# Prompt attention in three steps a round, each behind a whole projection tile, with larger first loads and a reordered last round

## The chip, the cores and the metric

The kernel runs on one core of one Trainium2 chip. The metric is device time in microseconds of one execution; the kernel before takes 373.02 us (median of 3 runs, 372.99 to 373.15). The engines are TensorE (PE, with its weight loads shown apart as PEld), VectorE (DVE), ScalarE (ACT), GpSimd (POOL) and SyncE (SP). SP and ACT each issue transfers on a queue of their own (q1 and q10 in the profile).

## The reference, cut to what matters

One step of a hybrid decoder layer, in float32, for a prompt of 512 tokens and 8 sequences of 8 sample tokens that have a cache of 2048 positions:

```python
proj = einsum(x, w_in)                      # (tokens, 1024) x (1024, 4096)
q, k, v, g_att, gb, gc, hh, g_conv = split(proj, 8)
# attention: three causal (window, dilation) branches, (128,1) (512,4) (2048,16),
# merged by their softmax denominators; prompt on itself, samples on cache + new
att = o_att * silu(g_att)
u = gc * hh;  y = conv3(u);  z = gb * y * silu(g_conv)
out = einsum(concat(att, z), w_out)
y = LayerNorm(2**0.25 * x + out) * ln_g + ln_b
# also returned: new K and V caches (the old ones moved by 8 positions), conv state
```

The three branches fold into one softmax with a mask of log counts, added before the exponential.

## The kernel before, in words

All 576 tokens are processed together. Every float32 product is made of three passes, `hi*hi + lo*hi + hi*lo`, where ACT casts a weight tile to its high part (`split_hi`, line 448) and DVE subtracts (`split_lo`, line 754). `w_in` comes in 32 tiles of 128 columns. `project(tile, h)` computes one tile for one half of the tokens (288 columns): 24 matmuls (lines 1099 to 1101) into bank `pj_a` (h = 0) or `pj_b` (h = 1). I call one such call a half.

After the first three tiles (v, q, k of head pair 0) there are four rounds, one for each head pair. A round projects the tiles C, H, B, G_CONV, the next pair's V, the gate, the next pair's Q and K (the last round has only C, H, B, G_CONV and the gate), and between the halves TensorE does the attention of this pair:

- Prompt: for query tiles u = 0 to 3, with 4, 3, 2 and 1 key blocks, `prompt_scores` (line 1170, bank `px`), on DVE `mask_prompt` and `norm_prompt`, on ACT `exp_prompt`; then `prompt_turn` (transposes, line 1187, bank `pt`), `move_prompt` on ACT (line 552), and `prompt_values` (line 1200, bank `po`).
- Samples: `sample_scores` in four pieces (lines 1221, 1227, bank `sc`), a softmax, `sample_turn` (line 1241), `sample_values` in ten pieces (lines 1257, 1264, `sc` again).

The order on each engine is written out by hand (`pe_round`, `pe_last_round`, `act_round`, `dve_round` and so on); engines run strictly in that order and wait on semaphores. The weight tiles have two slots, so `split_hi(tile)` waits for the second half of tile - 2, and `load_w(tile)` on SP waits for `split_lo(tile - 2)`. `copy_next` on ACT issues one of 60 copies of the caches from memory to memory; they are independent of the computation but share the 16 DMA engines with SP's loads.

In the last round the output weights `wo` arrive in 8 pieces into space that the attention has left; each is cast by ACT (`split_wo`, line 598) and subtracted by DVE (`split_wo_lo`, pieces 0 to 3, line 892) or POOL (pieces 4 to 7, line 431). `gate_half(i, gate, h)` on DVE is add, reciprocal (line 853), one or two products and the product with the projection, which frees the bank (line 869). `split_mix_first_lo` and `split_mix_lo` prepare the mixed features. After the last half comes the output product: 5 token tiles, the first in four parts (conv rows for both column halves, then attention rows for both), each piece of `wo` giving three matmuls (lines 1421 to 1423); then the LayerNorm of each tile on DVE.

Of the kernel before, what the change touches and what calls it, by code (L numbers as in the profile page):

```python
# [48 lines left out]
X_CHUNKS = ((0, 0, 1), (0, 1, 2), (0, 2, 4), (0, 4, 6), (0, 6, 8), (1, 0, 2), (1, 2, 4), (1, 4, 8))  # L49
W_CHUNKS = 5  # L50
# [29 lines left out]
def layer_step(nc, d):  # L80

    with ExitStack() as ctx:
# [50 lines left out]
        x_res = sb("x_res", [P, 2 * D_MODEL])  # L133
# [12 lines left out]
        res_in = [sem("res_in0"), sem("res_in1")]  # L146
# [44 lines left out]
        def two_tiles(weights, k0, k1):  # L191

            return weights[:, :].rearrange("p (s n) -> p s n", s=2)[:, :, k0 * P:k1 * P]
# [9 lines left out]
        negmax_pr, sum_pr, inv_pr = stat[:, 0:2], stat[:, 2:4], stat[:, 4:6]  # L203
# [26 lines left out]

        def out_banks(t):
            return (px[0], px[1]) if t % 2 == 0 else (pt[1], po)
# [16 lines left out]
        def _(sp):  # L249
            def load_w(tile):  # L250
# [3 lines left out]
                             d["w_tiles"][tile * P:(tile + 1) * P, :]).then_inc(w_in[slot], 16)  # L254
# [107 lines left out]
            sp.wait_ge(pr_pv, QT * NPAIR)  # L362
# [16 lines left out]
            for t in range(QT + 1):  # L379
                rows = P if t != SAMPLE_AT else NS  # L380
                if t >= 2:
                    sp.wait_ge(r_done, 2 * (t - 1))
                sp.dma_start(x_res[0:rows, t % 2 * 1024:(t % 2 + 1) * 1024],
                             d["x_rows"][y_rows(t), :]).then_inc(res_in[t % 2], 16)
                if t >= 1:
                    sp.wait_ge(ln_done, t)
                    rows = P if t - 1 != SAMPLE_AT else NS
                    sp.dma_start(d["y"][y_rows(t - 1), :], y_t[0:rows, (t - 1) % 2 * 1024:((t - 1) % 2 + 1) * 1024])\
                        .then_inc(y_out[(t - 1) % 2], 16)
# [8 lines left out]
        def _(pool):  # L398
# [29 lines left out]
            for n in range(NHP, KT):  # L428
# [10 lines left out]
        def _(act):  # L439
# [16 lines left out]
            def split_first(n):  # L456
                h, k0, k1 = X_CHUNKS[n]
                act.wait_ge(w_first_in[n], 16)
                nc.scalar.copy(two_tiles(w_hi, k0, k1), two_tiles(w_raw, k0, k1)).then_inc(w_hi_done, 1)
# [48 lines left out]
            def rows_v(i):  # L508
                act.wait_ge(vt_done, i + 1)
                if i:  # L510
                    act.wait_ge(pr_pv, QT * i)
# [14 lines left out]

            split_x(5)
            split_x(6)
            stage_v(0)
            split_x(7)  # L530
# [11 lines left out]
            def exp_prompt(i, u):  # L542
# [998 lines left out]
```

## Time and profile before

| what | value |
|---|---|
| median of 3 runs | 373.02 us |
| the profiled execution | 373.99 us, of which its span is 372.2 us |
| PE busy | 356.4 us (96%), 3266 matmuls |
| DVE, ACT, POOL busy | 202.6, 119.0, 20.4 us |
| DMA | 141.06 MB, mean 379 GB/s |
| first tiles; rounds 0 to 3; output product; rest | 0 to 29.5; 29.5 to 103.7, 178.3, 252.8, 312.4; to 364.9; to 372.2 us |

The span is what the trace covers; 1.8 us of the profiled execution lie outside it. A busy PE does not mean that each matmul runs at its best spacing, since matmuls overlap; the spacing of their starts is what counts. In the list of waits an engine's idle time is put down to the instruction that ended it.

### The profile page before, as it was taken

To read this page: it belongs to the slowest core of one execution; us is meant where nothing else is said; L and a number is where in the kernel's file an instruction comes from. 1 tells how busy PE (TensorE), PEld (TensorE's weight loads), DVE (VectorE), ACT (ScalarE), POOL (GpSimd) and SP (SyncE) were. 2 spreads that over 40 slices of the span, in tenths; PEclk is the share of its full clock that TensorE was granted. 3 is DMA by queue.
4 is the path that set the end of the run, shared out by engine and by line. 5 is a ranking of instruction groups with operands and counts; after the bars stand their busy time and mean duration, and the time that the engine had idled before them with its cause. 6 is when DMAs were issued, how large, how long until landed. Compare 5 with 4: busy or idle time off the path is not lost.

```text
span 372.2 us, 7719 instructions
## 1 busy us (share of the span) xinstructions
PE 356.4 (96%) x3266; PEld 313.2 (84%) x3266; DVE 202.6 (54%) x379; ACT 119.0 (32%) x242; POOL 20.4 (5%) x32
## 2 busy tenths in 40 slices
PE   6899999999999999999999999999999979999992
PEld 5799888899998888999988889998778968888781
DVE  3634436864134648641346486413437889394864
ACT  4633413442134324421443244214343653220000
POOL 0000000000100000001000000010000055200000
PEclk9999999999999999999999999999999998999997
DMA  7999999999999995999999999999999999999961
GB/s 214 404 417 422 424 415 417 411 396 415 403 418 417 419 364 201 364 407 404 400 418 408 421 410 386 422 421 395 417 416 417 414 414 316 377 343 375 368 235 56
DMA packets 36196, 141.06 MB, mean 379 GB/s; under 512 B 3521, under 2 KB 5441, under 8 KB 34113
## 3 DMA queue, kind: packets, MB, share of 16 engines
q1 hardware_dynamic: 19698, 73.20, 49.7%
q10 hardware_dynamic: 16464, 67.37, 46.5%
q8 instruction: 26, 0.43, 0.4%
q14 instruction: 8, 0.07, 0.0%
HBM read 135.80 MB, written 71.86 MB: 558 GB/s over the span
## 4 chain that ended last, share of the span: by engine, by line
PE 86%; DMA 6%; DVE 3%; ACT 2%; SPq 1%; issue 0%; ACTq 0%; DVEq 0%
PE pj_b L1099 10%; PE pj_a L1099 10%; PE pj_b L1101 8%; PE pj_b L1100 8%; PE pj_a L1100 8%; PE pj_a L1101 8%; PE sc L1221 5%; PE sc L1257 5%; DMA wo_raw<-in_w_out 4%; PE px L1421 3%; PE px L1423 3%; PE px L1422 3%; PE po L1200 3%; PE px L1170 3%; PE pt L1187 2%; DMA k_buf<-in_xT 2%
## 5 line engine op out<-in xcount | busy, mean ns | idle before, releaser
L1099 PE MATMUL pj_a<-x_hi,w_hi 128*128 128x288 f32 x256 | 79.3, 310 | 3.3 <-DVE x_lo L761 3.3
L1099 PE MATMUL pj_b<-x_hi,w_hi 128*128 128x288 f32 x256 | 79.2, 309 | 2.6 <-DVE mix L869 2.6
L1100 PE MATMUL pj_b<-x_lo,w_hi 128*128 128x288 f32 x256 | 76.2, 298 | 0.0
L1101 PE MATMUL pj_b<-x_hi,w_lo 128*128 128x288 f32 x256 | 76.0, 297 | 0.0
L1100 PE MATMUL pj_a<-x_lo,w_hi 128*128 128x288 f32 x256 | 75.6, 295 | 0.0
L1101 PE MATMUL pj_a<-x_hi,w_lo 128*128 128x288 f32 x256 | 75.3, 294 | 0.0
L1099 PEld LDWEIGHTS pj_a<-x_hi,w_hi 128*128 128x128 f32 x256 | 48.1, 188 | 12.1 <-issue 8.5
L1099 PEld LDWEIGHTS pj_b<-x_hi,w_hi 128*128 128x128 f32 x256 | 48.6, 190 | 6.7 <-DVE mix L869 2.8
L448 ACT CAST w_hi<-w_raw 128x1024 fp32r<-128x1024 f32 x30 | 31.4, 1046 | 56.9 <-PE pj_b L1101 42.0
L754 DVE TENSOR_TENSOR w_lo<-w_raw,w_hi 128x1024 fp32r<-128x1024 f32 x30 | 36.7, 1222 | 22.9 <-ACT w_hi L448 22.9
L1100 PEld LDWEIGHTS pj_b<-x_lo,w_hi 128*128 128x128 f32 x256 | 48.8, 191 | 0.0
L1101 PEld LDWEIGHTS pj_b<-x_hi,w_lo 128*128 128x128 f32 x256 | 48.8, 191 | 0.0
L1100 PEld LDWEIGHTS pj_a<-x_lo,w_hi 128*128 128x128 f32 x256 | 48.2, 188 | 0.1
L1101 PEld LDWEIGHTS pj_a<-x_hi,w_lo 128*128 128x128 f32 x256 | 48.2, 188 | 0.0
L853 DVE RECIPROCAL rg<-rg 128x288 f32<-128x288 f32 x16 | 31.2, 1953 | 0.6
L818 DVE CUSTOM_DVE_ANT_0 p_pr<-px,mask_pr 128x512 f32<-128x512 f32 (+3 forms) x32 | 14.4, 487 | 19.6 <-PE px L1170 19.6
L546 ACT ACTIVATE p_pr<-p_pr,stat 128x512 f32<-128x512 f32 (+3 forms) x32 | 17.7, 556 | 22.3 <-DVE stat L818 22.3
L1257 PE MATMUL sc<-v_buf,pt_s 128*32 128x128 f32 x640 | 21.4, 275 | 0.0
L1221 PE MATMUL sc<-k_buf,q_bd 128*32 128x320 f32 x256 | 20.5, 438 | 0.0
L552 ACT COPY pt_pr<-pt 128x512 f32<-128x512 f32 (+3 forms) x32 | 12.0, 429 | 23.5 <-PE pt L1187 23.5
L1257 PEld LDWEIGHTS sc<-v_buf,pt_s 128*32 128x32 f32 x640 | 16.3, 109 | 3.3 <-issue 3.3
L1421 PE MATMUL px<-wo,x_hi 128*128 128x512 f32 x40 | 15.8, 396 | 0.0
(143 smaller groups left out, 440.5 us busy)
## 6 DMA issues: line engine op xcount, KB each, us to landing
k_buf<-in_k_used SPq DMA_DIRECT2D x16, 1280.0 KB, 12.8
v_buf<-in_v_used SPq DMA_DIRECT2D x40, 512.0 KB, 17.2
out_k_used_out<-in_k_used ACTq DMA_DIRECT2D x16, 1280.0 KB, 13.7
out_v_used_out<-in_v_used ACTq DMA_DIRECT2D x20, 1024.0 KB, 13.9
w_raw<-in_w_tiles SPq DMA_DIRECT2D x30, 512.0 KB, 10.9
out_k_rest_out<-in_k_rest ACTq DMA_DIRECT2D x12, 1024.0 KB, 11.3
out_v_rest_out<-in_v_rest ACTq DMA_DIRECT2D x12, 1024.0 KB, 11.2
wo_raw<-in_w_out SPq DMA_DIRECT2D x8, 512.0 KB, 17.3
```

The source lines that it names most:

```text
L448: nc.scalar.copy(w_hi[:, c], w_raw[:, c]).then_inc(w_hi_done, 1)
L546: nc.scalar.activation(p, p, ACT.Exp, bias=negmax_pr[:, e:e + 1], scale=-1.0, accum_out=sum_pr[:, e:e + 1]).then_inc(pr_exp, 1)
L552: nc.scalar.copy(pt_pr[:, e * SEQ:e * SEQ + width(u)], pt[e][:, 0:width(u)]).then_inc(pr_moved, 1)
L754: nc.vector.tensor_tensor(w_lo[:, c], w_raw[:, c], w_hi[:, c].bitcast(F32), ALU.subtract)\
L818: nc.vector.tensor_tensor_reduce(out=p_pr[:, e * SEQ:e * SEQ + w], in0=px[e][:, 0:w], in1=mask_pr[:, SEQ - w:], scale=-SCALE, scalar=BIG, ...
L853: nc.vector.reciprocal(rg[:, c], rg[:, c]).then_inc(g_step, 1)
L1099: nc.tensor.matmul(out, w_hi[:, w], x_hi[:, c], start=(k == 0), stop=False)
L1100: nc.tensor.matmul(out, w_hi[:, w], x_lo[:, c], start=False, stop=False)
L1101: return nc.tensor.matmul(out, w_lo[:, w], x_hi[:, c], start=False, stop=(k == KT - 1))
L1221: last = nc.tensor.matmul(sc[r * 32:r * 32 + 32, 0:K_COLS], q, k_buf[:, k0:k0 + K_COLS], start=(b == 0), stop=(b == 1 and not ends), skip_ ...
L1257: last = nc.tensor.matmul(sc[r * 32:r * 32 + 32, b * P:(b + 1) * P], pt_s[:, t * P + r * 32:t * P + r * 32 + 32], v_buf[:, v0:v0 + P], sta ...
L1421: nc.tensor.matmul(out, m_hi, wo[:, hi], start=(n == 0), stop=False)
```

## The change

The three places below belong to the diff that follows them. `project(...)` rows are L1099 to L1101 before and L1116 to L1118 after.

TensorE in round 1, between the H halves. Before, the turn (`pt`) and the next scores (`px`) stand between the two halves of H:

```order
L1101 MATMUL pj_a<-x_hi,w_lo 128x288
L1187 MATMUL pt<-ident,p_pr 128x128 x8
L1170 MATMUL px<-qk 128x128 x6
L1099 MATMUL pj_b<-x_hi,w_hi 128x288
L1100 MATMUL pj_b<-x_lo,w_hi 128x288
```

After, both halves of H are done, and the sample scores (`sc`) follow in the same place:

```order
L1118 MATMUL pj_b<-x_hi,w_lo 128x288
L1206 MATMUL pt<-ident,p_pr 128x128 x8
L1188 MATMUL px<-qk 128x128 x6
L1240 MATMUL sc<-k_buf,q_bd 32x320 x8
L1116 MATMUL pj_a<-x_hi,w_hi 128x288
```

The same is done behind B, G_CONV and V; query tiles 2 and 3 share one step; the sample values, before two at a time after each half, come in groups of 4, 3 and 3 behind the gate, Q and K.

ACT in round 0, from the exponential of step 0. Before, the cast of tile G_CONV (the second `w_hi`) stands behind the next exponential (128x384):

```order
L546 ACTIVATE p_pr,stat<-p_pr,stat 128x512 x2
L558 COPY gcs<-pj_b 128x288
L448 CAST w_hi<-w_raw 128x1024
L474 DMA out_v_rest_out<-in_v_rest 16x16x1024
L552 COPY pt_pr<-pt 128x512 x2
L546 ACTIVATE p_pr,stat<-p_pr,stat 128x384 x2
L448 CAST w_hi<-w_raw 128x1024
```

After, it stands ahead of the move of step 0 (`pt_pr`) and of that exponential:

```order
L561 ACTIVATE p_pr,stat<-p_pr,stat 128x512 x2
L574 COPY gcs<-pj_b 128x288
L461 CAST w_hi<-w_raw 128x1024
L487 DMA out_v_rest_out<-in_v_rest 16x16x1024
L461 CAST w_hi<-w_raw 128x1024
L567 COPY pt_pr<-pt 128x512 x2
L561 ACTIVATE p_pr,stat<-p_pr,stat 128x384 x2
```

That cast waits for the tile's load, in both orders.

DVE in the last round, from the gates on. Before, four pieces of `wo` (`wo_raw`) stand ahead of the second conv gate (the row L858 and what follows):

```order
L892 TENSOR_TENSOR wo<-wo_raw,wo 128x1024 x2
L851 TENSOR_SCALAR rg<-rg 128x288
L853 RECIPROCAL rg<-rg 128x288
L856 TENSOR_TENSOR rg<-rg,y_pad 128x288
L869 TENSOR_TENSOR mix<-pj_a,rg 128x288
L892 TENSOR_TENSOR wo<-wo_raw,wo 128x1024 x2
L851 TENSOR_SCALAR rg<-rg 128x288
L853 RECIPROCAL rg<-rg 128x288
L858 TENSOR_TENSOR rg<-rg,y_pad 128x224
```

After, the end of that list, from the last gate on: two pieces of `wo`, before POOL's, are DVE's and come last, behind the split of the attention rows (`x_lo`):

```order
L911 TENSOR_TENSOR wo<-wo_raw,wo 128x1024
L870 TENSOR_SCALAR rg<-rg 128x288
L872 RECIPROCAL rg<-rg 128x288
L885 TENSOR_TENSOR rg<-rg,o_pr 128x224
L888 TENSOR_TENSOR mix<-pj_b,rg 128x288
L923 TENSOR_TENSOR x_lo<-mix,x_hi 128x4x128
L911 TENSOR_TENSOR wo<-wo_raw,wo 128x1024 x2
```

Pieces 0 and 1 now stand between the two conv gates, 2 and 3 around the first attention gate. POOL keeps pieces 6 and 7.

The diff, cut to its core:

```diff
+STEPS = ((0,), (1,), (2, 3))
-X_CHUNKS = ((0, 0, 1), (0, 1, 2), (0, 2, 4), (0, 4, 6), (0, 6, 8), (1, 0, 2), (1, 2, 4), (1, 4, 8))
-W_CHUNKS = 5
+X_CHUNKS = ((0, 0, 2), (0, 2, 4), (0, 4, 6), (0, 6, 8), (1, 0, 4), (1, 4, 8))
+W_CHUNKS = 4
-        x_res = sb("x_res", [P, 2 * D_MODEL])
+        x_res = sb("x_res", [P, (QT + 1) * D_MODEL])
...
-                    sp.dma_start(two_tiles(w_raw, k0, k1), d["w_tiles"][0:2 * P, k0 * P:k1 * P]
-                                 .rearrange("(s p) n -> p s n", s=2)).then_inc(w_first_in[n], 16)
+                    c = slice(2 * k0 * P, 2 * k1 * P)
+                    sp.dma_start(w_raw[:, c], d["w_first"][:, c]).then_inc(w_first_in[n], 16)
...
             for t in range(QT + 1):
-                if t >= 2:
-                    sp.wait_ge(r_done, 2 * (t - 1))
-                sp.dma_start(x_res[0:rows, t % 2 * 1024:(t % 2 + 1) * 1024],
-                             d["x_rows"][y_rows(t), :]).then_inc(res_in[t % 2], 16)
...
+                sp.dma_start(x_res[0:rows, t * 1024:(t + 1) * 1024], d["x_rows"][y_rows(t), :]).then_inc(res_in[t], 16)
+            for t in range(QT):
+                sp.wait_ge(ln_done, t + 1)
...
-            for n in range(NHP, KT):
+            for n in range(KT - 2, KT):
                 pool.wait_ge(wo_hi_done, n + 1)
...
             def act_round(i):
+                split_hi(t0 + 3)
                 move_prompt(i, 0)
...
                 exp_prompt(i, 1)
-                split_hi(t0 + 3)
+                copy_next()
+                split_hi(t0 + 4)
+                copy_next()
+                if i == 1:
+                    copy_next()
                 move_prompt(i, 1)
...
             def act_last_round(i):
...
                 exp_gate(t0 + G_CONV, 1)
                 split_mix_first()
                 copy_next()
+                split_wo(3)
+                exp_gate(gate_tile(i), 0)
+                copy_next()
                 split_wo(4)
                 split_wo(5)
-                copy_next()
-                exp_gate(gate_tile(i), 0)
+                exp_gate(gate_tile(i), 1)
+                split_mix(1)
                 copy_next()
                 split_wo(6)
                 split_wo(7)
...
             def pe_last_round(i):
...
                 prompt_scores(i, 1)
+                sample_scores(i, 1)
                 prompt_values(i, 0)
-                sample_scores(i, 1)
                 project(t0 + H, 0)
...
                 prompt_scores(i, 2)
+                sample_scores(i, 2)
                 prompt_values(i, 1)
-                sample_scores(i, 2)
                 project(t0 + H, 1)
                 prompt_turn(i, 2)
-                prompt_scores(i, 3)
-                prompt_values(i, 2)
                 sample_scores(i, 3)
```

Two copies move from the last round into round 1. `w_first` holds the first two weight tiles laid out by chunks, so that each partition's piece of a chunk is 2 KB in one run.

## Rows read from the trace of the kernel before

**Rows 1.** The page: TensorE's total, and the first projection line with its idle time.
```profile
PE 356.4 (96%) x3266; PEld 313.2 (84%) x3266; DVE 202.6 (54%) x379; ACT 119.0 (32%) x242; POOL 20.4 (5%) x32
...
L1099 PE MATMUL pj_a<-x_hi,w_hi 128*128 128x288 f32 x256 | 79.3, 310 | 3.3 <-DVE x_lo L761 3.3
```

**Rows 2.** Waits: engine and line, releaser: us in total, times, longest.
```profile
PE po L1200 <- ACT pt_pr L552: 1.5, 2, 0.9
```

**Rows 3.** Timeline of TensorE: start, length, instruction, [idle before and its releaser].
```profile
26.31 0.30 PE L1099 MATMUL pj_b<-x_hi,w_hi 128*128 128x288 f32 x1
...
29.51 0.30 PE L1099 MATMUL pj_a<-x_hi,w_hi 128*128 128x288 f32 x1
...
305.01 0.40 PE L1099 MATMUL pj_b<-x_hi,w_hi 128*128 128x288 f32 x1 [2.56 <-DVE mix L869]
```

**Rows 4.** Stretches: length; busy PE, PEld, DVE, ACT, POOL; clock; DMA share; GB/s.
```profile
5.00:10.00 5.00, 2.88 (x18) 2.50 (x17) 2.35 (x5) 1.98 (x4) 0.00 (x0) 1.00 0.99 311
...
145.00:150.00 5.00, 5.00 (x40) 5.00 (x39) 4.11 (x10) 2.13 (x5) 0.00 (x0) 1.00 0.28 103
...
178.30:252.80 74.50, 74.50 (x762) 66.77 (x758) 37.54 (x78) 23.93 (x52) 2.28 (x5) 1.00 1.01 411
...
307.50:310.00 2.50, 2.50 (x16) 2.34 (x18) 2.47 (x2) 1.04 (x1) 2.38 (x2) 0.57 1.04 310
```

**Rows 5.** Chain that ended last, round 1 on: start, time on the chain, group.
```profile
117.38 0.87 PE px L1170 x12
118.25 0.33 PE pj_b L1099
...
121.64 1.02 PE po L1200 x16
...
137.81 0.42 PE px L1170 x4
...
150.44 0.37 PE po L1200 x4
...
251.32 1.01 PE sc L1257 x32
...
309.98 1.88 PE sc L1257 x64
...
313.10 0.23 PE px L1423
```

**Rows 6.** Timeline of DVE, round 1: mask and norm of step 1, a tap.
```profile
118.30 0.56 DVE L818 CUSTOM_DVE_ANT_0 p_pr<-px,mask_pr 128x384 f32<-128x384 f32 x1 [1.29 <-PE px L1170]
...
120.44 0.75 DVE L830 TENSOR_SCALAR p_pr<-p_pr,stat 128x384 f32<-128x384 f32 x2
...
125.13 0.82 DVE L886 SCALAR_TENSOR_TENSOR y_pad<-u_pad,conv_w,y_pad 128x592 f32<-128x592 f32 x1
```

**Rows 7.** Timelines of SP and ACT: load and cast of round 0's G_CONV tile.
```profile
32.46 0.33 SPq L253 DMA_DIRECT2D w_raw<-in_w_tiles  x1
...
52.37 1.05 ACT L448 CAST w_hi<-w_raw 128x1024 fp32r<-128x1024 f32 x1 [6.71 <-DMA w_raw<-in_w_tiles]
```

**Rows 8.** Timeline of ACT, last round: casts of output weights that waited for their load.
```profile
297.73 1.05 ACT L598 CAST wo<-wo_raw 128x1024 fp32r<-128x1024 f32 x1 [3.39 <-DMA wo_raw<-in_w_out]
...
308.43 1.04 ACT L598 CAST wo<-wo_raw 128x1024 fp32r<-128x1024 f32 x1 [1.45 <-DMA wo_raw<-in_w_out]
```

**Rows 9.** Timelines of DVE and POOL: gate, output weights, a product beside POOL.
```profile
145.31 0.39 DVE L858 TENSOR_TENSOR rg<-rg,y_pad 128x224 f32<-128x224 f32 x1
...
293.57 0.30 DVE L851 TENSOR_SCALAR rg<-rg 128x288 f32<-128x288 f32 x1
...
296.76 1.21 DVE L892 TENSOR_TENSOR wo<-wo_raw,wo 128x1024 fp32r<-128x1024 f32 x1
...
301.67 2.34 POOL L431 TENSOR_TENSOR wo<-wo_raw,wo 128x1024 fp32r<-128x1024 f32 x1 [23.41 <-ACT wo L598]
...
302.28 1.98 DVE L858 TENSOR_TENSOR rg<-rg,y_pad 128x224 f32<-128x224 f32 x1
```

More of the change, by code:

```diff
@@ L145, in layer_step @@
         small_in, ln_in, ln_spread = sem("small_in"), sem("ln_in"), sem("ln_spread")
-        res_in = [sem("res_in0"), sem("res_in1")]
+        res_in = [sem(f"res_in{t}") for t in range(QT + 1)]
         wo_in = [sem(f"wo_in{n}") for n in range(KT)]
@@ L229, in width, with step_width, unit_cols @@
             return (QT - u) * P
+        def step_width(s):
+            return sum(width(u) for u in STEPS[s])
+        def unit_cols(u):
+            c0 = width(2) if u == 3 else 0
+            return c0, c0 + width(u)
         def out_banks(t):
@@ L253, in load_w @@
                 sp.dma_start(w_raw[:, slot * 1024:(slot + 1) * 1024],
-                             d["w_tiles"][tile * P:(tile + 1) * P, :]).then_inc(w_in[slot], 16)
+                             d["w_tiles"][(tile - 2) * P:(tile - 1) * P, :]).then_inc(w_in[slot], 16)
             def load_k(i, c):
@@ L1184, in prompt_turn @@
                         pe.wait_ge(s_moved, 4 * i)
-                    for k in range(QT - u):
+                    for k in range(step_width(s) // P):
                         c = e * SEQ + k * P
@@ L1188, in prompt_turn, with prompt_values @@
                     last.then_inc(pr_turned, 1)
-            def prompt_values(i, u):
-                n = QT * i + u
-                t = QT - 1 - u
-                pe.wait_ge(pr_moved, 2 * n + 2)
-                if u == 0 and i:
-                    pe.wait_ge(pr_out, i)
-                for k in range(t + 1):
-                    for e in range(2):
-                        v = k * P + e * 64
-                        last = nc.tensor.matmul(po[e * 64:e * 64 + 64, t * P:(t + 1) * P], v_rows[:, v:v + 64],
-                                                pt_pr[:, e * SEQ + k * P:e * SEQ + (k + 1) * P],
-                                                start=(k == 0), stop=(k == t))
+            def prompt_values(i, s):
+                pe.wait_ge(pr_moved, 2 * (N_STEPS * i + s) + 2)
+                if s == 0 and i:
+                    pe.wait_ge(pr_out, i)
+                for u in STEPS[s]:
+                    t = QT - 1 - u
+                    for k in range(t + 1):
+                        for e in range(2):
+                            v = k * P + e * 64
+                            c = e * SEQ + unit_cols(u)[0] + k * P
+                            last = nc.tensor.matmul(po[e * 64:e * 64 + 64, t * P:(t + 1) * P], v_rows[:, v:v + 64],
+                                                    pt_pr[:, c:c + P], start=(k == 0), stop=(k == t))
                 last.then_inc(pr_pv, 1)
```

211 lines of the change are left out of this document (102 added, 109 removed).

## The prediction

> **What bounds the kernel now.** I read the page first, then the stretches by stage, the chain, the waits, and the timelines of the last round. TensorE is busy 356.4 of 372.2 us [rows 1], so a gain must come from its work, its spacing or its few idle stretches. Of those there are three kinds: 3.3 us in the first tiles, behind the split of x [rows 1]; 1.5 us in the last round, behind ACT's moves of the turned probabilities [rows 2]; and 2.56 us ahead of the last gate half, behind a gate on DVE [rows 3]. After the last of these the granted clock averages 0.57 from 307.5 to 310 [rows 4], most of it at the lower level of 1.2 GHz, so that half lasts from 305.01 to 309.98, 4.97 us [rows 3, 5], where one with other work on both sides takes 3.39 (118.25 to 121.64) [rows 5]: 1.6 us more. The second thing to see is that two halves in a row take 3.20 us each (26.31 to 29.51) [rows 3]. Leaving the projection and coming back therefore costs 0.19 us. The third is the DMA: in round 2 its engines are busy all the time at 411 GB/s [rows 4]. TensorE does not wait there, but loads have little room.
>
> **Rounds 1 and 2.** Of 16 gaps behind halves, two hold only transposes; I leave them out, since transposes have the projection's shape. Of the other 14, the change keeps 9: five switches of 0.19, 0.95 us. Against that, transposes now stand between values and other attention work in two places (behind B and G_CONV); I charge half a switch for each, 0.18. Groups of a kind that become one also save their own start-up. For scores, 12 matmuls take 0.87 and 4 take 0.42 [rows 5], so 0.056 each and 0.20 once; for values 16 take 1.02 and 4 take 0.37 [rows 5], 0.15 once; for sample values 32 take 1.01 and 64 take 1.88 [rows 5], 0.14 once. One scores group, one values group and two sample-value groups go: 0.63. Together 0.95 - 0.18 + 0.63 = 1.40 us a round, the same matmuls being issued. Bounds: 0.6 if a switch is paid wherever the shapes change and none is saved, 1.6 without the two extra half switches. For the two rounds I take 2.8.
>
> What could be late there? The cast of G_CONV's tile moves ahead of step 0's move and step 1's softmax on ACT. Its slot comes free when half H 1 ends, 16.0 us into the round (four halves, 13.2, with 2.6 of attention work between them and 0.2 until the result is there), and step 1's probabilities are needed, by the same count, only at 26.5; cast 1.05, subtraction 1.2 and 2.9 from the mask to the norm (118.30 to 121.19) [rows 6] end at 21.2. So DVE and ACT hide it with 5 us to spare, if the load has landed.
>
> **The first loads and round 0.** Between 5 and 10 us the DMA engines are 0.99 busy but move 311 GB/s, against 411 at 1.01 later [rows 4]; before, the first pieces of weights are runs of 512 B and 1 KB. If the 2 KB runs bring the later rate, 5 us carry 0.5 MB more, 1.2 us of transfer. Bounds: 0 and 2. TensorE gains less, 0.8, because ACT now splits x in two long pieces ahead of the copy that frees the bank; so round 0 starts at 28.7 instead of 29.5.
>
> In round 0 the load is late: G_CONV's tile is issued at 32.46, and its cast, which waited 6.71 us, starts at 52.37 [rows 7], 19.9 us after. The bytes ahead of it do not change, so it should land 1.2 us earlier, at 51.2. Now step 1 hangs on it: in DVE's order there follow the cast (1.05), the subtraction (1.2), mask to norm (2.9) [rows 6], the sample mask (about 0.45), three taps (0.82 for one of the two long ones [rows 6], about 2.1 in all) and the product with B that frees the bank (about 0.46): 8.2 us. So G_CONV's first half starts at 59.4, where the work alone would allow 28.7 + 29.0 = 57.7. That is the time of before (29.5 + 29.9 = 59.4), so the first loads and the front of round 0 give nothing; behind G_CONV 0.5 of the 1.40 remains, mostly the gaps at Q and K. I take -0.5, with -2.2 (no wait) and +0.7 (load not earlier) as bounds.
>
> The Trainium skill (DMA: Bandwidth & Descriptors, Specifications) says that runs of 512 B already reach line rate. The stretch at 311 GB/s speaks against it, though it may be the start-up. By the rule the tile would land at 52.4, and the sum would be 1.2 us worse.
>
> **The last round.** The sample scores now stand ahead of step 0's values, and joint steps ahead of the later ones, so ACT's moves are done in time: the 1.5 us go. Two pieces of output weights leave the way of the second conv gate. Before, its DVE order held four pieces, of which the fourth was cast only at 297.73, after a wait for its load [rows 8]. Now I work it out from the round's start: the first conv gate ends at 41.7, two pieces (1.2 each [rows 9]) at 44.0, the second gate (3.4) at 47.4, and TensorE wants the bank at 47.6. So the 2.56 and the 1.6 go too, with 0.2 to spare. With one scores group less and a joint turn (0.5) that is 6.1 us: TensorE would begin the output product at 53.4 instead of 59.5.
>
> What is late next is the attention part of the first token tile. From 47.4 DVE does a split (0.6), piece 2 (1.2), the first attention gate (3.2: 293.57 to 296.76 [rows 9]), piece 3 (1.2) and the second attention gate from 53.6. ACT casts pieces 6 and 7 only behind its split of the attention rows, so POOL works on them from 54.2 on, 2.34 us each [rows 9]. A DVE product beside POOL took 1.98 instead of 0.39 [rows 9], until POOL's piece was done. So the gate ends at 57.4, the split of the attention rows waits for piece 7 and ends at 60.2, and pieces 4 and 5, now DVE's, at 61.4 and 62.6. TensorE is through its conv parts at 53.4 + 24 x 0.233 = 59.0 [rows 5]. It waits 2.4 and then 0.5: 2.8 or 2.9 us, I take 2.8. Without POOL beside it DVE would be done in time but for 0.1; with loads 2 us later the wait would be 4.8.
>
> Here the Trainium skill weighs against the change (SBUF — State Buffer, Who interferes with whom): a DVE instruction with two SBUF inputs is blocked by a POOL instruction that reads SBUF, for the whole instruction. The product at 302.28 agrees. Without the rule this stage would give 6.0 us, with it 3.3.
>
> **Edits at nothing.** The five residual buffers remove DVE waits, but TensorE hides those through the output product, and the end is the last tile's chain, which stays. If that cover went, two waits of before would show there. The copies moved into round 1 fall into the hole at 145 to 150, where the DMA share is 0.28 [rows 4]. POOL's fewer pieces leave its broadcast early.
>
> **Sum.** -0.5 - 2.8 - 6.1 + 2.8 = -6.6: span 365.6, profiled execution 373.99 - 6.6 = 367.4. The runs' median stood 0.97 below the profiled execution, so 366.4.
>
> **The rivals.** (1) Nothing new waits. For it: both new waits come from estimates of a microsecond or two. Then 2.2 + 2.8 + 6.0 = 11.0, 362.0; chance 0.20. (2) The idle of 2.4 us ahead of the attention part lowers the clock as the 2.56 us did, for another 1.6: 368.0. Against it: the idle at the start (3.3 us in all) leaves a clock of 1.00 in 5 to 10 [rows 4]. Chance 0.14. (3) Slower: the loads starve. Round 2 was already full; round 1 now holds two more copies of over a megabyte each, and rounds are shorter. G_CONV's load is issued 0.4 us into a round; as its cast precedes G_CONV's first half by 8.2 us, and that is due at 29.3, the wait decides from a landing 21 us after the round's start, and each microsecond then costs one. Landing after 24.4 in rounds 1 and 2 costs 3.3 each, and output weights 2 us late 2 more: 366.4 + 8.6 = 375.0. For it: 19.9 us in round 0 [rows 7]. Against it: there the four key loads of the first round stood close together ahead of it in the same queue; later they are spread. Chance 0.06. (4) The joined places save no switch (0.6 a round): 366.4 + 1.6 = 368.0; chance 0.06.
>
> **How the numbers follow.** The forecast, 366.4, has 0.54, with a range of its own from 364.5 to 368.0. The whole range, 362.0 to 369.5, reaches to rival 1 and adds 1.5 us to rivals 2 and 4 for loads that are late; about 0.18 lies outside. Slower by over 0.2% (0.7 us, about what a measurement can tell) is rival 3, 0.06; within 0.2% 0.03, from its milder forms; faster 0.91.
>
> **What would show it.** Right: rounds 1 and 2 at 73.1 us instead of 74.5, halves in a row at 3.20; a TensorE wait in round 0 ahead of the turn of step 1 and at G_CONV; none at the last gate half; one of 2 to 3 us in the first output tile, released by DVE beside POOL. Wrong: waits of TensorE in rounds 1 and 2, a low clock after the output wait, or round 0 without a wait.

## The result, and the profile after

The kernel after takes 368.77 us (median of 4 runs, 367.95 to 370.32), where the kernel before takes 373.0 beside it (372.96 to 373.15): a ratio of 0.9891, with a 95% interval of 0.9852 to 0.9929. That is faster, and inside the predicted range, but 2.4 us above the predicted 366.4. Timed again in two of the sets below, the ratio was 0.9923 (0.9895 to 0.9951) and 0.9916 (0.9883 to 0.9949). There the runs of the kernel before lie up to 5.3 us apart and those of the kernel after up to 3.8, so small differences below are read from the profiles as well as from medians, and medians are compared within one set, on one chip. Medians and ranges leave out runs over 1.5% above the fastest of their kernel: three of the twelve with the first loads of before, one of the twelve of the control, one of the twelve with the old end of the last round, the profiled one, and five of the kernel before. The profiled execution of after takes 368.0 us, with a span of 366.2, against 373.99 and 372.2 before. So the two profiled executions lie 6.0 us apart, where the medians lie 4.2 apart here and 2.9 and 3.7 in the two sets: the account by stages below is that of this pair of executions, not of the medians.

First the page, TensorE's total and the first projection line, which answer to [rows 1]:

```profile
PE 350.6 (96%) x3266; PEld 310.6 (85%) x3266; DVE 200.9 (55%) x374; ACT 117.4 (32%) x231; POOL 15.2 (4%) x30
...
L1116 PE MATMUL pj_a<-x_hi,w_hi 128*128 128x288 f32 x256 | 78.9, 308 | 3.6 <-DVE x_lo L775 1.9
```

TensorE does the same 3266 matmuls, in 5.8 us less of busy time, and the idle time ahead of this line has not gone down (0.54 of its 3.6 us is a new wait, at G_CONV).

The timeline of TensorE shows where the stages begin and every wait behind the start. It answers to [rows 2, 3]:

```profile
28.69 0.30 PE L1116 MATMUL pj_a<-x_hi,w_hi 128*128 128x288 f32 x1
...
56.43 0.77 PE L1206 MATMUL pt<-ident,p_pr 128*128 128x128 f32 x5 [1.52 <-DVE p_pr L849]
59.93 0.37 PE L1116 MATMUL pj_a<-x_hi,w_hi 128*128 128x288 f32 x1 [0.54 <-DVE y_pad L949]
103.79 0.40 PE L1116 MATMUL pj_a<-x_hi,w_hi 128*128 128x288 f32 x1
177.03 0.40 PE L1116 MATMUL pj_a<-x_hi,w_hi 128*128 128x288 f32 x1
250.28 0.40 PE L1116 MATMUL pj_a<-x_hi,w_hi 128*128 128x288 f32 x1
263.08 0.55 PE L1220 MATMUL po<-pt_pr,v_rows 128*64 128x128 f32 x6 [0.46 <-ACT pt_pr L567]
298.32 0.40 PE L1116 MATMUL pj_b<-x_hi,w_hi 128*128 128x288 f32 x1
304.17 0.50 PE L1430 MATMUL px<-wo,w_lo 128*128 128x512 f32 x1
311.60 0.48 PE L1430 MATMUL px<-wo,x_hi 128*128 128x512 f32 x1 [1.57 <-DVE wo L911]
...
312.15 0.39 PE L1432 MATMUL px<-wo,x_lo 128*128 128x512 f32 x1
312.64 0.50 PE L1430 MATMUL px<-wo,x_hi 128*128 128x512 f32 x1
```

The differences of these starts, and of the same starts before, give the account:

| stage | before | after | difference | predicted |
|---|---|---|---|---|
| up to round 0 | 29.51 | 28.69 | -0.82 | -0.8 |
| round 0 | 74.22 | 75.10 | +0.88 | +0.3 |
| round 1 | 74.55 | 73.24 | -1.31 | -1.40 |
| round 2 | 74.55 | 73.25 | -1.30 | -1.40 |
| last round | 59.54 | 53.89 | -5.65 | -6.1 |
| first token tile | 11.30 | 13.48 | +2.18 | +2.8 |
| sum | | | -6.02 | -6.6 |

The span fell by 6.0, so nothing else moved. The half at 298.32, the one that waited 2.56 us at 305.01 before, has no wait.

The stretches by stage (columns as in [rows 4]):

```profile
28.70:103.80 75.10, 73.04 (x759) 66.34 (x757) 38.22 (x78) 23.94 (x48) 2.11 (x5) 1.00 1.01 407
103.80:177.00 73.20, 73.20 (x762) 66.66 (x758) 37.38 (x77) 23.89 (x50) 2.10 (x5) 1.00 1.00 399
177.00:250.30 73.30, 73.30 (x763) 66.70 (x759) 36.59 (x76) 22.61 (x50) 1.05 (x5) 1.00 1.02 419
250.30:304.20 53.90, 53.44 (x614) 46.94 (x610) 33.22 (x70) 25.25 (x51) 0.38 (x2) 1.00 1.00 403
304.20:317.60 13.40, 11.72 (x52) 8.90 (x49) 10.55 (x9) 3.82 (x5) 4.92 (x2) 1.00 0.99 352
```

TensorE idles 2.06 us in round 0, not at all in rounds 1 and 2, 0.46 in the last round and 1.57 in the first token tile; the clock is 1.00 in all of them. The DMA engines are busy nearly throughout; in round 1, where the two copies were added, most of the hole of [rows 4] is filled (from 145 to 150 us their share is now 0.81).

The cause of the waits stands on ACT and DVE. On ACT, two casts of weight tiles that waited for their load; the first answers to [rows 7]:

```profile
51.59 1.05 ACT L461 CAST w_hi<-w_raw 128x1024 fp32r<-128x1024 f32 x1 [11.93 <-DMA w_raw<-in_w_tiles]
...
261.00 1.05 ACT L461 CAST w_hi<-w_raw 128x1024 fp32r<-128x1024 f32 x1 [0.91 <-DMA w_raw<-in_w_tiles]
```

On DVE, round 0 behind the first of these casts, then the first token tile, where the rows answer to [rows 9]:

```profile
52.68 1.23 DVE L768 TENSOR_TENSOR w_lo<-w_raw,w_hi 128x1024 fp32r<-128x1024 f32 x1 [7.77 <-ACT w_hi L461]
...
55.95 0.75 DVE L849 TENSOR_SCALAR p_pr<-p_pr,stat 128x384 f32<-128x384 f32 x2
...
59.33 0.46 DVE L949 TENSOR_TENSOR y_pad<-pj_a,y_pad 128x288 f32<-128x288 f32 x1
...
306.29 1.22 DVE L885 TENSOR_TENSOR rg<-rg,o_pr 128x224 f32<-128x224 f32 x1
307.54 0.46 DVE L888 TENSOR_TENSOR mix<-pj_b,rg 128x288 f32<-128x288 f32 x1
307.91 2.40 DVE L923 TENSOR_TENSOR x_lo<-mix,x_hi 128x512 fp32r<-128x512 f32 x1
310.24 2.35 DVE L911 TENSOR_TENSOR wo<-wo_raw,wo 128x1024 fp32r<-128x1024 f32 x2
```

And POOL's two pieces beside them:

```profile
304.85 4.92 POOL L444 TENSOR_TENSOR wo<-wo_raw,wo 128x1024 fp32r<-128x1024 f32 x2 [29.19 <-ACT wo L614]
```

The norm at 55.95 is what the turn at 56.43 waits for, and the product at 59.33 frees the bank for 59.93: both are queued behind the load that ended at 51.59. The gate's product at 306.29 and the split at 307.91 take 1.22 and 2.40 us, and the split ends 0.5 us behind POOL (309.77); the two pieces behind it cost the usual 1.2 each. The second of them, piece 5, ends at 312.59, and TensorE's row at 312.64 comes 0.49 us behind the one before it, where others are 0.23 apart. That is a second wait of about 0.26; it has no idle time of its own in the list, because the recorded lengths of matmuls overlap.

### The profile page after: what moved, and what is told of

It reads as the page before. It is cut to its first block, busy times and chain, and to the rows that moved or that the text cites. A ratio compares the mean times of both kernels' runs of the same rounds, so it can differ in the third digit from the quotient of the medians.

```text
span 366.2 us, 7689 instructions
## 1 busy us (share of the span) xinstructions
PE 350.6 (96%) x3266; PEld 310.6 (85%) x3266; DVE 200.9 (55%) x374; ACT 117.4 (32%) x231; POOL 15.2 (4%) x30
## 4 chain that ended last, share of the span: by engine, by line
PE 56%; DMA 26%; DVE 10%; ACT 4%; SPq 1%; issue 1%; ACTq 1%; DVEq 0%
DMA w_raw<-in_w_tiles 24%; PE pj_a L1116 6%; PE pj_b L1116 5%; PE pj_b L1118 5%; PE pj_a L1117 5%; PE pj_a L1118 5%; PE pj_b L1117 5%; PE sc L1276 3%; PE px L1430 3%; PE px L1432 2%; PE px L1431 2%; PE sc L1240 2%; DMA k_buf<-in_xT 2%; DVE rg L872 2%; DVE w_lo L768 2%; ACT w_hi L461 2%
## 5 line engine op out<-in xcount | busy, mean ns | idle before, releaser
L1116 PE MATMUL pj_a<-x_hi,w_hi 128*128 128x288 f32 x256 | 78.9, 308 | 3.6 <-DVE x_lo L775 1.9
L1116 PE MATMUL pj_b<-x_hi,w_hi 128*128 128x288 f32 x256 | 76.7, 300 | 0.0
L1118 PE MATMUL pj_b<-x_hi,w_lo 128*128 128x288 f32 x256 | 75.3, 294 | 0.0
L1118 PE MATMUL pj_a<-x_hi,w_lo 128*128 128x288 f32 x256 | 75.3, 294 | 0.0
L1116 PEld LDWEIGHTS pj_a<-x_hi,w_hi 128*128 128x128 f32 x256 | 48.0, 187 | 12.3 <-issue 9.4
L1116 PEld LDWEIGHTS pj_b<-x_hi,w_hi 128*128 128x128 f32 x256 | 48.0, 187 | 1.6 <-issue 1.3
L1118 PEld LDWEIGHTS pj_b<-x_hi,w_lo 128*128 128x128 f32 x256 | 48.2, 188 | 0.0
L1118 PEld LDWEIGHTS pj_a<-x_hi,w_lo 128*128 128x128 f32 x256 | 48.2, 188 | 0.0
L1276 PE MATMUL sc<-v_buf,pt_s 128*32 128x128 f32 x640 | 20.2, 275 | 0.0
L1430 PE MATMUL px<-wo,x_hi 128*128 128x512 f32 x40 | 16.0, 400 | 1.7 <-DVE wo L911 1.6
L1431 PE MATMUL px<-wo,x_hi 128*128 128x512 f32 x40 | 15.8, 396 | 0.0
```

What stands on the lines that cost most here:

```text
L1116: nc.tensor.matmul(out, w_hi[:, w], x_hi[:, c], start=(k == 0), stop=False)
L1118: return nc.tensor.matmul(out, w_lo[:, w], x_hi[:, c], start=False, stop=(k == KT - 1))
L1276: last = nc.tensor.matmul(sc[r * 32:r * 32 + 32, b * P:(b + 1) * P], pt_s[:, t * P + r * 32:t * P + r * 32 + 32], v_buf[:, v0:v0 + P], sta ...
L1430: nc.tensor.matmul(out, m_hi, wo[:, hi], start=(n == 0), stop=False)
L1431: nc.tensor.matmul(out, m_hi, wo[:, lo], start=False, stop=False)
```

## The experiments

Three sets, each on one chip. The kernel before ran beside each set, with medians of 372.05, 372.89 and 372.93 us. The kernel after ran in the first and the third set only, so times of the second can be held against before alone.

**The kernel after, again (first set).** No edit.

> The changed kernel once more, nothing edited. Its four runs so far are 367.95, 368.0, 369.55 and 370.32 us with granted clocks of 0.995, 0.995, 0.991 and 0.991, while the kernel before repeats within 0.2 us. Theory 1 (the idle of 1.6 us ahead of the attention part of the output product lowers the clock in some runs): five more runs fall into the same two groups, about 368.0 and 369.5 to 370.3, and the profile of a run of the longer group shows a clock below 0.9 in the microseconds behind that idle. Theory 2 (a chance of those four runs): all five lie within 0.3 us of 368.0.

Measured: 369.19 us (367.77 to 371.13, 12 runs), not two groups but a spread from end to end. Theory 2 falls. The cause named by theory 1 falls as well, for this profiled run, one of the longest at 371.13: the wait ahead of the attention part is there, at 1.58, and the clock behind it is 1.00. Its span is 3.1 us longer because of another place. TensorE in the last round:

```profile
264.73 1.29 PE L1220 MATMUL po<-pt_pr,v_rows 128*64 128x128 f32 x16 [2.07 <-ACT pt_pr L567]
```

ACT's cast in front of those moves:

```profile
262.66 1.04 ACT L461 CAST w_hi<-w_raw 128x1024 fp32r<-128x1024 f32 x1 [2.52 <-DMA w_raw<-in_w_tiles]
```

And the stretches around it (clock in the third column from the end):

```profile
262.00:264.00 2.00, 0.66 (x12) 0.07 (x4) 0.26 (x1) 1.34 (x2) 0.00 (x0) 1.00 1.01 413
264.00:266.00 2.00, 1.27 (x17) 0.95 (x17) 1.92 (x5) 1.20 (x4) 0.00 (x0) 0.87 1.03 422
266.00:268.00 2.00, 2.00 (x10) 2.00 (x9) 1.15 (x4) 0.78 (x4) 0.00 (x0) 0.50 1.02 412
268.00:270.00 2.00, 2.00 (x13) 2.00 (x13) 0.17 (x2) 0.00 (x0) 0.00 (x0) 0.77 1.03 418
```

The load of tile B landed 1.7 us later than in the first profile; the wait grew from 0.46 to 2.07, and behind it the clock fell to 0.50, the level of 1.2 GHz. The wait costs 1.6 us more and the clock some 1.5. Rounds 1, 2 and 3 start within 0.04 us of where they start in the first profile.

**All output weights on DVE (first set).**

```diff
 (POOL)
-            for n in range(KT - 2, KT):
-                pool.wait_ge(wo_hi_done, n + 1)
...
+            pool.wait_ge(wo_lo_done, KT)
 (DVE, end of dve_last_round)
                 split_wo_lo(5)
+                split_wo_lo(6)
+                split_wo_lo(7)
```

> The changed kernel, but VectorE subtracts pieces 6 and 7 of the output weights too, behind 4 and 5; GpSimd touches none. Theory 1 (GpSimd's 4.9 us on pieces 6 and 7 block VectorE: the product of the last gate takes 1.22 instead of 0.39, x_lo 2.40 instead of 0.69, two pieces 2.35 each instead of 1.21): the gate's product back at 0.4, x_lo at 0.7, four pieces at 1.2 end near 312, and the wait of TensorE in the first output tile falls from 1.57 to under 0.4; that tile takes 11.3 to 11.8 us instead of 13.5, and the time is about 2 us below the changed kernel's, 366.0, without the longer group of runs. Theory 2 (VectorE itself is the bound of this stretch, and two more pieces of 1.2 us come on top): the wait moves to pieces 6 and 7 and grows to about 3 us, 369.5.

Measured: 367.03 us (366.36 to 367.82), 2.16 below the kernel after. Theory 1 holds. DVE in the same place:

```profile
306.35 0.39 DVE L881 TENSOR_TENSOR rg<-rg,o_pr 128x224 f32<-128x224 f32 x1
306.77 0.46 DVE L884 TENSOR_TENSOR mix<-pj_b,rg 128x288 f32<-128x288 f32 x1
307.15 0.68 DVE L919 TENSOR_TENSOR x_lo<-mix,x_hi 128x512 fp32r<-128x512 f32 x1
307.75 4.63 DVE L907 TENSOR_TENSOR wo<-wo_raw,wo 128x1024 fp32r<-128x1024 f32 x4
```

Four pieces end at 312.38, before the two of the kernel after (312.59). TensorE waits 0.17, and the first token tile takes 11.93 us instead of 13.48. One number in the expectation was misread: 2.35 is the row of two pieces, so those were never slowed. POOL cost the gate 0.83 and the split 1.72. This profile has no wait at the last round's step 0 either, so the median's 2.16 may hold a little of that.

**G_CONV's tile behind step 1, in round 0 (first set).**

```diff
 (ACT; on DVE split_lo(t0 + 3) moves likewise behind the taps)
-                split_hi(t0 + 3)
+                if i:
+                    split_hi(t0 + 3)
                 move_prompt(i, 0)
...
                 exp_prompt(i, 1)
+                if not i:
+                    split_hi(t0 + 3)
```

> The changed kernel, but in round 0 alone the cast of tile G_CONV stands behind step 1's exponentials on ScalarE, and its subtraction behind the conv taps on VectorE. Theory 1 (the load, which lands at 51.6, stands in the way of step 1 by order alone): TensorE waits neither ahead of the turn of step 1 (1.52) nor at G_CONV (0.54); round 1 starts 2.0 us earlier, at 101.8, and the time falls by 2.0 to 366.0. Theory 2 (the rounds are bounded by the loads, so what is saved in round 0 is waited for later): round 1 starts 2 us earlier, but waits for weights of 1 to 2 us appear in rounds 1 or 2, and the time falls by less than 0.7 us. Theory 3 (the load pins G_CONV's first half itself): the 1.52 goes, the 0.54 grows to 2, and nothing is won.

Measured: 366.65 us (366.0 to 367.55), 2.54 below the kernel after. The tile's cast starts at 51.96, as late as ever, and TensorE begins G_CONV without a wait:

```profile
56.99 0.40 PE L1122 MATMUL pj_a<-x_hi,w_hi 128*128 128x288 f32 x1
```

Round 1 starts at 101.71. Theory 1 holds: the order made the wait, not the load. Of the 2.08 us about 0.7 is an earlier start of round 0 in this profile, and 0.72 comes back at tile V, whose bank the conv gate frees late: DVE's order has step 2's mask and that gate behind the subtraction of V's tile, which waits for its load. Theories 2 and 3 fall.

**Both edits (first set).**

> The two edits above together. Theory 1: the gains add, -2 and -2: 364.0 us. Theory 2 (what is saved in round 0 comes back as waits for the loads, of the output weights above all, which are issued when the last round's attention frees their place): no more than the better one of the two alone, about 366.

Measured: 364.86 us (364.34 to 366.13), 4.33 below the kernel after, where the two alone gave 2.16 and 2.54. The gains add; theory 2 falls. The wait at tile V is there in round 0 (1.21) and, new, in round 2 (0.36).

**Tile B's cast behind step 0's move, in the last round (second set).**

```diff
 (ACT; on DVE split_lo(t0 + 2) moves behind mask_prompt(i, 1))
-                split_hi(t0 + 2)
                 move_prompt(i, 0)
+                split_hi(t0 + 2)
                 exp_prompt(i, 1)
```

> The changed kernel, but in the last round the cast of tile B stands behind step 0's move on ScalarE, and its subtraction behind step 1's mask on VectorE. In two profiles of the changed kernel that cast waited 0.91 us (261.00, span 366.2) and 2.52 us (262.66, span 369.3) for its load, TensorE waited 0.46 and 2.07 behind it ahead of step 0's values, and in the second the granted clock fell to 0.50 behind that wait. Theory 1 (this wait and the clock behind it make the spread of the changed kernel's runs, 367.8 to 371.1): no wait ahead of the values, clock 1.00 from 262 to 280 in the profile, all runs within 0.6 us, median 367.5. Theory 2 (the late load only meets the next engine: its subtraction delays the load of the last tile and of the output weights, and the wait moves to the last gates or the output product): a wait of 1 us or more behind 290, median about 369 as before. Theory 3 (the spread has another cause): the runs still spread by 2 us or more.

Measured: 367.82 us (367.19 to 368.99, 6 runs). The wait is gone and the clock is 1.00 from 250 to 350 us. That much of theory 1 holds, and theory 2 falls. But the runs still spread by 1.8 us, where theory 3 had 2 or more. So this wait is the cause of the one long profile; that it makes the spread of the other runs isn't shown. The two edits of the first set leave this cast where it was, and their runs spread by only 1.5 us.

**The old end of the last round (second set).** ACT and DVE from the first conv gate on, and POOL with pieces 4 to 7, in the order of before:

```diff
 (DVE)
+                split_wo_lo(0)
+                split_wo_lo(1)
                 z_read(i)
                 gate_half(i, 0, 0)
-                split_wo_lo(0)
-                split_wo_lo(1)
+                split_wo_lo(2)
+                split_wo_lo(3)
                 gate_half(i, 0, 1)
```

> The changed kernel with the end of the last round in the order of before, on ScalarE and VectorE from the first conv gate on: four pieces of output weights ahead of the second conv gate, and GpSimd does pieces 4 to 7. Theory 1 (the two pieces on the way of the second conv gate make the idle ahead of the last gate half, and that idle the slow clock): a TensorE wait of about 2.5 us ahead of the last gate half, a clock near 0.6 behind it, together 4 us; the wait of 1.57 and the slow feed in the first output tile (2.2) go, as VectorE has no pieces left; so 1.5 to 2.5 us slower than the changed kernel, 371. Theory 2 (the earlier steps of the attention brought the gates forward, not this order): no wait at the last gate half, and the time falls by the 2.2 us, to 367.

Measured: 370.17 us (367.56 to 371.78, 11 runs), a ratio to before of 0.9921, which the runs alone cannot tell from the kernel after (0.9923 and 0.9916). The profile shows the mechanism. TensorE:

```profile
302.35 0.61 PE L1114 MATMUL pj_b<-x_hi,w_hi 128*128 128x288 f32 x1 [3.25 <-DVE mix L888]
```

and the stretches behind it:

```profile
302.00:304.00 2.00, 1.65 (x7) 1.65 (x8) 2.00 (x2) 0.69 (x1) 2.00 (x1) 0.50 0.68 264
304.00:306.00 2.00, 2.00 (x10) 2.00 (x10) 2.00 (x2) 0.35 (x1) 1.77 (x2) 0.50 0.76 262
```

The wait at the last gate half is back, with the lower clock level behind it, and the wait in the output product is gone: its first tile takes 11.45 us. So the order of the output weights, not the earlier attention steps, removed the idle of [rows 3]; theory 2's first part falls. The profiled run took 373.31 us, so how large the wait is in the other runs stays open.

**The old places with three steps (second set).** Rounds 0 to 2 as before, without a fourth step (shown for H; the other tiles and the orders of ACT and DVE go back likewise):

```diff
 (PE)
                 project(t0 + H, 0)
-                project(t0 + H, 1)
                 prompt_turn(i, 0)
                 prompt_scores(i, 1)
+                project(t0 + H, 1)
+                prompt_values(i, 0)
                 sample_scores(i, 1)
```

> The changed kernel with rounds 0 to 2 in the places of before: each stage of the prompt attention between two halves of a tile, sample values two at a time; the three steps (query tiles 2 and 3 joint) stay. Theory 1 (a leave and return costs 0.19 us wherever shapes change, a group's start-up 0.14 to 0.20): against before, rounds 1 and 2 lose one scores and one values group (0.35) and two switches (0.38), 73.8 us each where before took 74.55 and the changed kernel 73.25; round 0, where G_CONV's cast no longer stands ahead of step 1, 73.5 where the changed kernel takes 75.1. In sum 0.5 us faster than the changed kernel. Theory 2 (only the start-ups count, a switch costs nothing): rounds 1 and 2 at 73.6 or less. Theory 3 (the places give everything, the joint step nothing): rounds 1 and 2 at 74.5.

Measured: 367.2 us (366.62 to 368.44), a ratio of 0.9876 to before. The stretches are the three rounds:

```profile
28.30:101.80 73.50, 73.50 (x758) 66.39 (x756) 37.96 (x78) 24.14 (x48) 2.29 (x5) 1.00 1.02 416
101.80:175.60 73.80, 73.80 (x762) 66.70 (x758) 37.34 (x77) 23.86 (x50) 2.28 (x5) 1.00 1.01 401
175.60:249.50 73.90, 73.90 (x764) 66.73 (x759) 37.44 (x77) 23.97 (x50) 2.28 (x5) 1.00 1.02 418
...
312.00:314.00 2.00, 2.00 (x7) 1.52 (x6) 1.52 (x2) 0.00 (x0) 0.00 (x0) 0.50 0.98 356
```

By their starts the rounds take 73.51, 73.82 and 73.83 us, where theory 1 had 73.5, 73.8 and 73.8. Of the 1.30 us that a round saves, the joint step gives 0.73 and the places with the sample-value groups 0.57. In round 0 the old places are 1.6 us better. The last row is a surprise: here the idle of 1.57 us ahead of the attention part is followed by a clock of 0.50, and the first token tile takes 15.2 us.

**All late casts (second set).** The edits of the two output and conv experiments and of tile B's together, and tile V behind step 2:

```diff
 (ACT)
-                split_hi(t0 + 4)
...
                 exp_prompt(i, 2)
+                split_hi(t0 + 4)
 (DVE)
-                split_lo(t0 + 4)
                 mask_prompt(i, 2)
                 norm_prompt(i, 2)
                 mask_sample(i, 2)
+                split_lo(t0 + 4)
                 z_read(i)
```

> The edits of wo_dve, conv_late and b_late together, and tile V's cast and subtraction behind step 2's exponentials and norm in rounds 0 to 2 (in the run of both edits TensorE still waited 1.21 us in round 0 and 0.36 in round 2 for the conv gate on VectorE, queued behind that tile's load). Theory 1: no wait for a load stands ahead of an attention stage any more; 1.2 us below the 364.9 of both, and with b_late's gain 363.0 to 363.7, runs within 0.6 us. Theory 2 (the weight loads themselves bound the rounds: each is issued when the tile two before it is split, 16 us from issue to landing, so a later subtraction makes the next load later): waits of TensorE for weights at the start of a projection, and no gain over 364.9.

Measured: 363.49 us (362.79 to 364.4, 6 runs), a ratio of 0.9772 (0.9725 to 0.9818) to before. Behind the start TensorE waits 0.18 us in all. In the profile theory 1 holds; that the time lies below that of both edits isn't settled, since they ran in another set, and the intervals of the ratios overlap (0.9761 to 0.9831 there). The spread is 1.6, not 0.6: in the profiled run, the one at 364.4, a first piece of x landed late, TensorE waited 2.22 us at 7.55, and the clock was 0.50 from 8 to 11 us.

**The kernel after as control (third set).**

> The changed kernel again, nothing edited, as the control of this set on its chip. Theory: 367.8 to 371.1 us as in its earlier twelve runs, median about 369; the start of round 0 in its profile between 28.0 and 29.5 us, as in the nine profiles with the same first loads so far (27.95 to 29.48).

Measured: 369.19 us (367.54 to 371.36, 11 runs). Round 0 starts at 28.45.

**The first loads of before (third set).**

```diff
-X_CHUNKS = ((0, 0, 2), (0, 2, 4), (0, 4, 6), (0, 6, 8), (1, 0, 4), (1, 4, 8))
-W_CHUNKS = 4
+X_CHUNKS = ((0, 0, 1), (0, 1, 2), (0, 2, 4), (0, 4, 6), (0, 6, 8), (1, 0, 2), (1, 2, 4), (1, 4, 8))
+W_CHUNKS = 5
```

The layout of the first two weight tiles in memory and ACT's splits of x go back with them.

> The changed kernel with the first loads of before: eight pieces of x, five of the first two weight tiles with runs of 512 B and 1 KB. Theory 1 (the larger pieces bring the bytes sooner, and what they gain passes on, since the tile that round 0 waits for also lands sooner): 200 to 330 GB/s in the first 10 us in place of the changed kernel's, round 0 starts at 29.5 instead of 28.7, round 1 0.8 us later, and the time is 0.8 us above the changed kernel's. Theory 2 (round 0 waits for G_CONV's load, whose landing the first loads don't set): round 0 starts later, round 1 at the same time, and the time is the same within 0.4 us.

Measured: 371.08 us (368.7 to 372.2, 9 runs), 1.9 above the control; with the runs left out counted, 2.0. Neither theory had it. Round 0 starts at 28.38, no later than with the larger loads. Most of the loss is in round 0. G_CONV's cast on ACT:

```profile
52.51 1.05 ACT L461 CAST w_hi<-w_raw 128x1024 fp32r<-128x1024 f32 x1 [12.73 <-DMA w_raw<-in_w_tiles]
```

and the stretch 6 us behind it:

```profile
58.00:60.00 2.00, 2.00 (x15) 1.67 (x15) 1.93 (x5) 1.51 (x3) 0.00 (x0) 0.50 1.02 410
```

TensorE waits 1.01 ahead of step 0's values and then 1.67 ahead of the turn, and behind these two waits the clock falls to 0.50. Round 0 takes 77.22 us, 1.8 more than in the control's profile.

The cast starts 0.8 us later than the control's (51.68) and 0.9 later than in the first profile of after. That doesn't show that the first loads make the tile late: in the eleven profiles with the larger loads and the change's order at the start, it starts anywhere from 51.16 to 52.99. Two rows from these, the cast in the run of both edits, and TensorE ahead of step 0's values with the old end of the last round:

```profile
52.99 1.05 ACT L457 CAST w_hi<-w_raw 128x1024 fp32r<-128x1024 f32 x1 [4.21 <-DMA w_raw<-in_w_tiles]
...
54.05 1.09 PE L1218 MATMUL po<-pt_pr,v_rows 128*64 128x128 f32 x16 [0.76 <-ACT pt_pr L567]
```

So the pair of waits comes with the larger loads too: 0.76 and 1.67 us in that run, 0.41 and 1.68 with all output weights on DVE, both without a fall of the clock. What the first loads do show is their rate. From 2 to 5 us the two profiles with the short runs (before and this one) have 227 and 207 GB/s, the twelve with the larger loads 252 to 298; from 5 to 10 us it is 311 and 341 against 310 to 371. How the loads make the runs 1.9 us longer stays open.

**Two residual buffers (third set).** x_res, its semaphores and SP's loop as before.

> The changed kernel with two residual buffers in place of five, loaded as before. Theory 1 (TensorE hides VectorE's waits for the residual through the output product, and the end is the last tile's chain): the time is the same within 0.4 us. Theory 2 (the loads then stand behind VectorE's step of two tiles before and land late beside the last copies): VectorE waits for a residual at the last tile and the end is 0.5 to 1.5 us later.

Measured: 369.29 us (368.37 to 371.22, 8 runs), 0.1 above the control. In the profile VectorE waits 9.6 us for residuals, 3.9 of them at the last token tile, as theory 2 had it, but the end doesn't come later: the last steps agree with the control's within 0.1 us. Theory 1 holds.

**The copy of V ahead of the last split of x (third set).**

```diff
 (ACT, on top of the kernel with all late casts)
             split_x(4)
-            split_x(5)
             stage_v(0)
+            split_x(5)
```

> The kernel of all_late, and at the start the copy of the first half of V on ScalarE stands ahead of the last split of x, not behind it. In all profiles so far TensorE waits 0.4 to 1.1 us for that copy (14.8 to 15.6, released late by the split). Theory 1: the wait goes to the split of x itself, round 0 starts 0.3 to 0.6 us earlier, and the time is 0.3 to 0.6 below all_late's 363.5: 363.0. Theory 2 (VectorE's split of the last pieces of x is what ends last, and it now comes 0.4 later): no change, 363.5.

Measured: 363.71 us (363.26 to 366.15), a ratio of 0.9757 (0.9718 to 0.9796) to before. The wait for the copy is gone, one of 0.68 for the split of x stands in its place, and round 0 starts at 28.55, within what the kernel after shows. Whether it gains on the version above is not settled. The version itself beats both kernels: 5.5 us below the control. Its rounds and first token tile:

```profile
28.55:101.48 72.93, 72.93 (x758) 66.36 (x756) 38.49 (x78) 24.15 (x48) 2.11 (x5) 1.00 1.02 417
101.48:174.73 73.25, 73.25 (x762) 66.68 (x759) 37.36 (x77) 23.82 (x50) 2.10 (x5) 1.00 1.01 403
174.73:247.98 73.25, 73.25 (x763) 66.68 (x759) 36.58 (x76) 22.42 (x49) 1.05 (x5) 1.00 1.02 415
247.98:301.33 53.35, 53.35 (x613) 46.92 (x609) 33.29 (x70) 24.95 (x51) 0.38 (x2) 1.00 1.01 409
301.33:313.27 11.94, 11.77 (x55) 9.07 (x51) 11.28 (x11) 4.44 (x5) 3.62 (x2) 1.00 0.99 376
```

Against the kernel after these are 2.2, 0, 0, 0.5 and 1.5 us: the waits that the change had brought in.

## Why the prediction was right, point by point

**Rounds 1 and 2: right.** 1.31 and 1.30 us against 1.40, without a wait. The working by switches and start-ups was tested by itself, where it gave 73.8 for the old places with three steps and 73.82 was measured. Rival 4 falls.

**Round 0: the mechanism right, the size short by 0.6.** The load of G_CONV stood in the way of step 1, as the text had it. The cast came at 51.59 instead of the predicted 51.2, and from the cast to G_CONV it took 8.34 us instead of 8.2, so that half began at 59.93, not at 59.4. Putting the cast behind step 1 took both waits away, which shows that the order made them.

**The first loads: the number right by luck, its reason not shown.** Round 0 began at 28.69, as forecast, but with the old loads it began at 28.38, and over the eleven profiles with the larger loads and the change's order at the start it lies between 27.95 and 29.48. The text's premise, that the 2 KB runs bring the later rate of 411 GB/s, did not come: from 5 to 10 us the kernel after moved 329 GB/s, and the version with the short runs 341. So the 311 GB/s of before in that stretch is no sign that short runs are slow there; only from 2 to 5 us do the larger loads move more in every profile. The term of 1.2 us for an earlier landing of G_CONV's tile has no run that shows it: the landing moves by 1.8 us among profiles with the same loads. By the medians the larger loads are worth 1.9 us, where the text has "the first loads and the front of round 0 give nothing"; by what path stays open.

**The last round: right but for a wait that wasn't seen.** -5.65 against -6.1. The difference is the 0.46 us ahead of step 0's values. The text said "ACT's moves are done in time: the 1.5 us go", and looked only at what stands ahead of the moves on TensorE, not at the cast of tile B ahead of them on ACT. That cast stood there before too; in the ten profiles that have it there in the new order, TensorE's wait lies between nothing and 2.07 us. With it moved the round takes 53.4 us, which is -6.2. The gates were placed well: the second conv gate ended 47.7 us into the round (predicted 47.4), and TensorE wanted the bank at 48.0 (47.6). With the old order the wait and the slow half were there again.

**The output product: the mechanism right, 0.6 too much in the sum.** Waits of 1.57 and about 0.26, and a tile longer by 2.18, in place of 2.4 + 0.5. POOL was through at 309.77, 5.6 us into the stage; the text had it done with piece 7 at 5.5. Behind that the text has the split end at 60.2, 6.8 us into the stage. Its own terms don't give that: POOL is done at 58.9, and with the 0.6 that the text has for the other split it ends at 59.5, which is 6.1. Measured were 6.1. From 59.5 the same working gives waits of 1.7 and 0.5, 2.2 in all, where the tile is 2.18 longer. With 2.2 the sum would have been -7.2, so this error made up for half of what round 0, the last round and rounds 1 and 2 fell short. The rule of the Trainium skill that the text names (SBUF — State Buffer, Who interferes with whom), that a POOL instruction that reads SBUF blocks DVE products with two SBUF inputs, agrees with the rows at 306.29 and 307.91; with POOL idle the two took 0.39 and 0.68.

**From the sum to the median: the step that was off.** The steps gave 367.4 for the profiled execution, which took 368.0. The text then took off 0.97, because "the runs' median stood 0.97 below the profiled execution" before. That was the place of one run of another kernel in its own spread, and nothing in the trace carries it over. After, the median stood 0.77 above the profiled execution. This step makes 1.7 of the 2.4 us. The median of 368.77 lies inside the whole range, but 0.8 above the forecast's own range (364.5 to 368.0), and the larger sets, with 369.19 both times, come within 0.3 us of the end of the whole range.

**The rivals.** Rival 1 named the right goal: without the two new waits the text had 362.0, and the version without them runs at 363.7. Rival 2 was right as a mechanism, in the wrong place: behind an output wait of 1.57 to 1.88 us the clock fell in only one of eight profiles, but an idle of 2.07 us in the last round did lower it. Rival 3, in its milder form, made the one long profile of the kernel after: a load that landed 1.7 us later, met by a cast that stands ahead of an attention stage. That this makes all the runs differ is likely, not shown. Rounds 1 and 2 did not starve.

**The edits at nothing: right as far as tested.** Two residual buffers gave the same time. Round 1, with its two more copies, takes as long as round 2, and behind the first token tile both profiles take 48.5 us; POOL's earlier broadcast was not tested by itself.

## What to carry to other kernels

An instruction that waits for a load must not stand ahead of work that the bounding engine needs soon, on any of the engines that feed it; here the casts of G_CONV, V and B, with their subtractions, and POOL's two pieces, which slowed DVE beside them, cost some 5 us together, and moving them cost nothing that the runs show. When stages are gathered behind a longer stretch of the main engine, go through each feeding engine's order once more and ask of every waiting instruction what is queued behind it. Take the time from the profiled execution to the median as a spread, not as a shift.

## What the runs showed of the hardware that was not expected

- The length of an idle stretch alone did not tell whether the clock falls. Behind idles of 2.07, 2.56 and 3.25 us in the last round it fell to 0.50. Behind the one of 1.57 or 1.58 in the output product it stayed at 1.00 in six profiles and fell to 0.50 in the seventh; behind 1.88 it stayed. Two shorter idles close together, 1.01 and 1.67 us, lowered it too, where 0.76 and 1.67 in the same place did not.
- In one profile a late first piece of x (2.22 us of idle up to 7.55) was followed by a clock of 0.50 from 8 to 11 us. In the kernel before, 2.12 us of idle up to 9.65 left it at 1.00. So the idle at the start, which the text had brought up against rival 2, doesn't always leave the clock alone.
- The start differs from run to run: with the same first loads round 0 began anywhere from 27.95 to 29.48 us. The same holds for a load: the cast of round 0's G_CONV tile, which waits for its load, starts from 51.16 to 52.99. A gain of less than 1 us there can't be read from one profile each.
